# Input projections of a gated linear attention block, two weight jobs at a time, as seven block products with shared operand sums

**Trace summary.** One profiled execution on the slowest core, in us unless ns is written; L12 is line 12 of the kernel. 1 busy time (PEld: TensorE's weight loads), 2 busy tenths in 40 slices (PEclk: granted clock), 3 DMA queues, 4 the chain that ended last, 5 costly groups with the idle time before them and its releaser, 6 DMA issues.

```text
span 3370.6 us, 43537 instructions
## 1 busy us (share of the span) xinstructions
PE 3316.9 (98%) x15738; PEld 2733.5 (81%) x15738; DVE 1938.0 (57%) x2454; ACT 1399.8 (42%) x2422; POOL 1471.0 (44%) x996
## 2 busy tenths in 40 slices
PE   8999999999999999999999999999999999999999
PEld 7778888888888887777888888887888888778887
DVE  6666762854444587784375444457745546535455
ACT  6446660544444436764144445545423324112011
POOL 1121114467777730024346777773534435223340
PEclk9999999999999999999999999999999999999999
DMA  5010012322333331111232233332111111111241
GB/s 217 20 44 17 18 41 100 137 100 100 106 107 119 113 141 41 47 47 70 75 137 99 102 125 113 111 115 108 51 50 62 37 62 50 57 44 62 100 149 63
DMA packets 70968, 283.18 MB, mean 84 GB/s; under 512 B 8048, under 2 KB 12656, under 8 KB 61328
## 3 DMA queue, kind: packets, MB, share of 16 engines
q1 hardware_dynamic: 60176, 236.35, 19.9%
q10 hardware_dynamic: 10624, 44.63, 3.6%
HBM read 249.23 MB, written 30.41 MB: 83 GB/s over the span
## 4 chain that ended last, share of the span: by engine, by line
PE 84%; DVE 6%; issue 3%; ACT 3%; POOL 2%; DMA 0%; ACTq 0%; DVEq 0%; SPq 0%; POOLq 0%
PE G L1062 37%; PE AUX L1469 13%; PE G L1532 10%; PE G L1556 4%; PE G L1805 3%; PE G L1301 2%; PE AUX L1684 2%; PE AUX L1582 2%; PE AUX L1363 2%; POOL slot_lo L890 1%; PE AUX L1430 1%; PE AUX L1353 1%; PE G L1184 1%; PE AUX L1343 1%; PE G L1124 1%
## 5 line engine op out<-in xcount | busy, mean ns | idle before, releaser
L1062 PE MATMUL G<-Hhi,whi 128*128 128x512 f32 x1552 | 631.6, 407 | 7.4 <-DVE Hlo L3062 2.8
L841 POOL CAST whi<-wraw 128x1024 fp32r<-128x1024 f32 (+1 forms) x123 | 135.8, 1104 | 1104.1 <-PE G L1062 593.9
L1062 PE MATMUL G<-Hlo,whi 128*128 128x512 f32 x1552 | 605.6, 390 | 0.0
L1062 PE MATMUL G<-Hhi,wlo 128*128 128x512 f32 x1552 | 605.6, 390 | 0.0
L1062 PEld LDWEIGHTS G<-Hhi,whi 128*128 128x128 f32 x1552 | 292.1, 188 | 74.5 <-issue 7.1
L1062 PEld LDWEIGHTS G<-Hlo,whi 128*128 128x128 f32 x1552 | 292.3, 188 | 62.7 <-issue 5.7
L1062 PEld LDWEIGHTS G<-Hhi,wlo 128*128 128x128 f32 x1552 | 291.8, 188 | 61.9
L843 POOL TENSOR_TENSOR wlo<-wraw,whi 128x1024 fp32r<-128x1024 f32 (+1 forms) x123 | 307.0, 2496 | 9.9
L890 POOL TENSOR_TENSOR slot_lo<-raw_even,slot_hi 128x512 fp32r<-128x512 f32 x156 | 207.9, 1333 | 120.1 <-ACT slot_hi L2189 118.5
L890 POOL TENSOR_TENSOR slot_lo<-raw_odd,slot_hi 128x512 fp32r<-128x512 f32 x156 | 204.6, 1315 | 102.8 <-ACT slot_hi L2189 102.8
L3286 DVE TENSOR_TENSOR X<-G,X 128x1024 f32<-128x1024 f32 x120 | 146.7, 1223 | 142.5 <-PE G L1532 142.5
(11 more groups left out here) (547 smaller groups left out, 8083.5 us busy)
## 6 DMA issues: line engine op xcount, KB each, us to landing
wraw<-wjobs SPq DMA_DIRECT2D x148, 512.0 KB, 3.2
b_hi<-operand_tiles SPq DMA_DIRECT2D x60, 512.0 KB, 6.4
b_lo<-operand_tiles SPq DMA_DIRECT2D x60, 512.0 KB, 7.1
raw_even<-up_units SPq DMA_DIRECT2D x14, 1024.0 KB, 4.8
raw_odd<-up_units SPq DMA_DIRECT2D x14, 1024.0 KB, 4.8
raw_even<-down_units SPq DMA_DIRECT2D x12, 1024.0 KB, 4.7
raw_odd<-down_units SPq DMA_DIRECT2D x12, 1024.0 KB, 4.7
mw_raw<-wjobs SPq DMA_DIRECT2D x16, 512.0 KB, 5.0
```

What stands on the lines that cost most here:

```text
L841: pool.tensor_copy(whi[:, par, 0:kt], wraw[:, par, 0:kt]).then_inc(w_hi, 1)
L1062: mm = pe.matmul(G[:, par if psum is None else psum, cols], w[:, par, k, :], x[:, k, cols], start=(i == 0 and j == 0), stop=(i == kt - 1 a ...
```

**Starting point.**

| | value |
|---|---|
| measured, median of 3 | 3370.66 us |
| span of the profiled execution | 3370.6 us |
| PE (TensorE) busy | 3316.9 us, 98% |
| PEld (weight loads, beside PE) busy | 2733.5 us, 81% |
| DVE (VectorE) busy | 1938.0 us, 57% |
| POOL (GpSimd) busy | 1471.0 us, 44% |
| ACT (ScalarE) busy | 1399.8 us, 42% |
| DMA, mean rate | 84 GB/s |
| chain that ended last, share of PE | 84% |

**Task.**

```python
def _layer(x, w_in, w_alpha_up, b_alpha, gla_norm_g, w_pool_grp, pool_scale,
           b_merge, w_proj_a, w_proj_b, w_out, ln_g, ln_b):
    h = x @ w_in
    q, k, v, gate_a, alpha_low, pool_in, gate_b, merge_logits = jnp.split(h, IN_OFFSETS, axis=-1)
    ...
    o = _gla_chunked(qh, kh, vh, lah)
    o = o * lax.rsqrt(jnp.mean(jnp.square(o), axis=-1, keepdims=True) + EPS_2) * gla_norm_g
    y_a = o.reshape(B, S, GLA_DV).astype(x.dtype) * jax.nn.silu(gate_a)
    y_b = _multiscale_pool(pool_in, w_pool_grp, pool_scale).astype(x.dtype) * jax.nn.silu(gate_b)
    gates = jax.nn.sigmoid(merge_logits + b_merge)
    g_a, g_b = jnp.split(gates, N_BRANCHES, axis=-1)
    merged = g_a * (y_a @ w_proj_a) + g_b * (y_b @ w_proj_b)
    y = merged @ w_out
    return _layernorm(DEEPNORM_ALPHA * x + y, ln_g, ln_b)
```

**Change tried.** Of the 56 jobs the first four stay as they are. The other 52 become 26 units of two jobs. A unit splits its weights (1024 rows x 256 columns) and the activations (1024 x 1024 tokens) in 2 x 2 blocks and forms the four result blocks from seven block products; a product is 4 row tiles x 3 passes = 12 matmuls of 128x512, added to other products in PSUM banks of G. The sums of activation blocks (t1, t2, t4 and the difference t3) are made once, during the first four jobs and at the start of head 0; t4 and the block b21 share one place, and one of the two is loaded from DRAM for each unit in four transfers. For each unit GpSimd makes four sums of weight blocks of 128x512 and seven low parts, ScalarE seven high parts and three or four copies out of PSUM, VectorE the last additions and the scaling. The gated output ya leaves for DRAM after each head and comes back for proj_a. Loops over the heads and groups are unrolled. With what is left out marked by "...", the diff is this:

```diff
 
+UNITS = 5 * KV - 1 + 3 + KV
+GATE_UNIT = UNITS - KV
+USED = 2 * MLP_USES
+T_SUMS = 4 * unit_of(2, 0, 0)
+SUMMED = T_SUMS + 4
+COPIED, READ = copied_to(2, 0, 0), read_to(2, 0, 0)
+HIGHS, LOWS = highs_to(2, 0, 0), tiles_to(2, 0, 0)
+KV_SAVED, KV_IN, T_LOW = 160, 32, 2 * EARLY
+PAIRS, RAWS = 8, (first_raw(2, 0), first_raw(2, 1))
+UNIT_ORDER = (UP_ORDER[1], UP_ORDER[0])
...
+def unit_banks(i):
+
+    return ((0, 2, 1), (3, 2, 1), (0, 2, 3), (1, 2, 3))[i % 4]
+
+
+PART_ENDS = ((14, 23, 33, 43, 53, 63, 73, 84),) + ((10, 21, 31, 42, 52, 63, 73, 84),) * (KV - 1)
+SPAN_PARTS = (2, 2, 2, 1, 2, 2, 2, 1)
+
+
+def products_in(h, phase):
+
+    ends = (0,) + PART_ENDS[h]
+    return [35 * h + p for p in range(21) if ends[phase] < 4 * (p + 1) <= ends[phase + 1]]
+
+
...
+        def pair_operand(name, part, k):
+
+            H = (Hhi, Hlo)[part]
+            if name in ("t1", "t2"):
+                return TX[:, k + (4 if name == "t2" else 0), slice(HALF, S) if (name == "t1") == (part == 0) else slice(0, HALF)]
+            low = name in ("b11", "t3")
+            return H[:, k + (0 if low else 4), slice(0, HALF) if name in ("b11", "b21", "t4") else slice(HALF, S)]
...
+        def staging(i):
+
+            if i >= GATE_UNIT - 3:
+                return (gate_st, ya)[(i - (GATE_UNIT - 3)) % 2]
+            return (ya, gate_st, T, T, T)[i % 5]
+
...
+            def load_pair(i):
+
+                n = unit_job(i)
+                sp.dma_start(pair_raw[i % 2][:], wjobs[n:n + 2].rearrange("a p n -> p a n")).then_inc(down_in[i % 2], 16)
+
+            def load_streamed(i):
+
+                sp.wait_ge(m_used, USED + 7 * i + 2)
+                for half in range(2):
+                    ks = slice(2 * half, 2 * half + 2)
+                    for part in range(2):
+                        sp.dma_start(streamed_tiles(part)[:, ks, :].bitcast(F32), operand_tiles[i % 2, part][:, ks, :])\
+                          .then_inc(up_in[half], 16)
+
...
+            def around_pairs():
+
+                sp.wait_ge(norm_s["lo"], tiles_before("nfin") + KT)
+                for part in range(2):
+                    sp.dma_start(operand_tiles[1, part], streamed_tiles(part).bitcast(F32)).then_inc(kv_saved, 16)
+                sp.wait_ge(w_split, START["gla"] + 4)
+                for par in range(2):
+                    sp.nop().then_inc(w_loaded[par], UNITS * 16)
+                load_pair(0)
+                sp.wait_ge(m_uh, HIGHS + 1)
+                sp.dma_start(operand_tiles[0, 0], t4_out_hi[:].bitcast(F32)).then_inc(kv_saved, 16)
+                sp.wait_ge(early_lo, T_LOW + 2)
+                for n in range(2):
+                    sp.dma_start(operand_tiles[0, 1][:, 2 * n:2 * n + 2, :], t4_out_lo[n][:].bitcast(F32)).then_inc(kv_saved, 16)
+                sp.wait_ge(job_done, START["gla"] + 4)
+                load_pair(1)
+                sp.wait_ge(kv_saved, KV_SAVED + 80)
+                for i in range(UNITS):
+                    load_streamed(i)
+                    if i + 2 < UNITS:
+                        sp.wait_ge(m_lo, USED + 7 * (i + 1))
+                        load_pair(i + 2)
+                    if i == GATE_UNIT + 1:
+                        sp.wait_ge(p_mm, KV)
+                        sp.wait_ge(kv_in, KV_IN + KV * 16)
+                        for h in range(KV):
+                            sp.dma_start(ya_raw[:, 2 * h:2 * h + 2, :], ya_tiles[h]).then_inc(kv_in, 16)
+                    if i == UNITS - 2:
...
+            pool.wait_ge(x_saved, 16 + 64)
+            pool.wait_ge(norm_s["lo"], tiles_before("nfin") + KT)
+            total(x11, x11, x12, ALU.subtract)
+            total(x12, x22_, x12, ALU.subtract)
+            split(START["gla"] + 2, START["gla"] // 2 + 1, 0, True)
+            pool.wait_ge(m_sum, T_SUMS + 2)
+            total(x22_, x22_, x11, ALU.add)
+            pool.wait_ge(m_sum, T_SUMS + 3)
+            total(x21, x21, x22_, ALU.subtract)
+            split(START["gla"] + 3, START["gla"] // 2 + 1, 1, True)
+            pool.wait_ge(m_sum, T_SUMS + 4)
+            pool.wait_ge(m_uh, HIGHS + 1)
+            for n in range(2):
+                pool.tensor_tensor(t4_out_lo[n][:], X[:, 4 + 2 * n:6 + 2 * n, 0:HALF], t4_out_hi[:, 2 * n:2 * n + 2, :],
+                                   ALU.subtract).then_inc(early_lo, 1)
+            pool.wait_ge(m_uh, HIGHS + 2)
+            pool.tensor_tensor(TX[:, 4:8, HALF:S], x22_, TX[:, 4:8, 0:HALF], ALU.subtract).then_inc(early_lo, 1)
...
+            def pair_low(n):
+
+                i, j = n // 7, n % 7
+                name = order_of(i)[j]
+                a11, a12, a21, a22 = (pair_block(i, x) for x in ("a11", "a12", "s3", "a22"))
+                if j == 0:
+                    pool.wait_ge(down_in[i % 2], (PAIRS + i // 2 + 1) * 16)
+                    pool.wait_ge(m_lo, USED + n)
+                    pool.tensor_tensor(pair_s1[:], a21, a22, ALU.add).then_inc(m_sum, 1)
+                    pool.tensor_tensor(a21, a11, a21, ALU.subtract).then_inc(m_sum, 1)
+                pool.wait_ge(m_hi, USED + n + 1)
+                pool.tensor_tensor(cell_lo[n % 3][:], pair_block(i, FACTORS[name][0]), cell_hi[n % 3][:], ALU.subtract)\
+                    .then_inc(m_lo, 1)
+                if name == "p1":
+                    pool.wait_ge(m_lo, USED + n + 1)
+                    pool.wait_ge(m_sum, SUMMED + 4 * i + 2)
+                    pool.tensor_tensor(a11, pair_s1[:], a11, ALU.subtract).then_inc(m_sum, 1)
+                elif name == "p6":
+                    pool.wait_ge(m_lo, USED + n + 1)
+                    pool.tensor_tensor(a11, a11, a12, ALU.subtract).then_inc(m_sum, 1)
...
+            def pair_ahead(n):
+
+                if n + 3 < 7 * UNITS:
+                    pair_low(n + 3)
+
+            def decayed(h, step):
+
+                pool.wait_ge(g_exp, h * (STEPS + 1) + step)
+                pool.wait_ge(g_w, h * STEPS + min(step, STEPS))
+                pool.tensor_tensor(dq[:], gq[:], decs[step % 2][:], ALU.mult).then_inc(g_dq, 1)
+
+            for n in range(3):
+                pair_low(n)
+            for h in range(KV):
+                for phase in range(STEPS):
+                    decayed(h, phase + 1 if phase < LEVELS else STEPS + 1)
+                    for n in products_in(h, phase):
...
+                    pair_ahead(n)
+            for n in range(7 * (GATE_UNIT - 3), 7 * UNITS):
+                pair_ahead(n)
+            pool.nop().then_inc(w_hi, 2 * UNITS)
+            pool.nop().then_inc(w_split, 2 * UNITS)
+            for par in range(2):
+                n = START["proj_a"] + par
...
 
-                        for q in range(first, last_part):
-                            if not (last and q >= 128):
-                                next_part(q % 16, h * HEAD_JOBS + (START["gla"] + 4 + q // 16), q // 16 % 2, shift, eng="dve")
-
+                        for q in range(140 * h + first, min(140 * h + last_part, 28 * (GATE_UNIT - 3))):
+                            pair_part(q)
+
+                    ends = PART_ENDS[h]
                     weights(0)
                     turn_values(h, 0)
-                    parts(0, 8)
+                    parts(0, 7)
                     turn_values(h, 1)
-                    parts(8, 12)
...
+            def pair_part(q):
+
+                i, j, k = q // 28, q % 28 // 4, q % 4
+                n, first = 7 * i + j, i % 2 == 0
+                name = order_of(i)[j]
+                weight, x = FACTORS[name]
+                a, d, e = unit_banks(i)
+                bank = {"p1": a, "p6": a, "p7": a, "p5": d, "p3": d, "p2": e, "p4": a if first else e}[name]
+                start = name in ("p1", "p5", "p2") or (name == "p4" and not first)
+                copied, left = copies_before(i), copies_before(i - 1)
+                if k == 0:
+                    if name == "p1":
+                        if i < 2:
+                            pe.wait_ge(evac["dve"], BASE["gla"]["dve"] + 5 + i)
+                        elif first:
+                            pe.wait_ge(c_row[1], i - 1)
+                        else:
+                            pe.wait_ge(m_exit, READ + left)
+                    elif j == 1:
+                        if i:
+                            pe.wait_ge(m_exit, READ + left + (2 if first else 1))
+                    elif name == "p6":
+                        pe.wait_ge(m_x, COPIED + copied + 1)
+                    elif name == "p5":
+                        if i:
+                            pe.wait_ge(m_exit, READ + left + 3)
+                        else:
+                            pe.wait_ge(evac["dve"], BASE["gla"]["dve"] + 6)
+                    elif name == "p7":
+                        pe.wait_ge(m_x, COPIED + copied + (2 if first else 3))
+                    elif name == "p3":
+                        pe.wait_ge(m_x, COPIED + copied + (3 if first else 4))
+                    elif name == "p4":
+                        pe.wait_ge(m_exit, READ + copied + 2)
```

(176 more changed lines are left out.)

319 lines of the change are left out of this document (217 added, 102 removed).

**Estimate beforehand.** The prediction took TensorE to bound the kernel where the change acts: 3370.7 - 121.7 us for 312 removed matmuls + 15 us of added waits = 3264 us, with a range of 3250 to 3292 us.

**After the run.** Change in run time: +1.2%.

The changed kernel takes 3412.28 us (median of 4 runs, 3409.3 to 3416.15), the kernel before 3370.39 us in the same comparison: a ratio of 1.0122, with a 95% interval of 1.0109 to 1.0134. It is 42 us slower, where 107 us less were forecast.

The account below looks back on a forecast made before the run.

Parts of the forecast that it names:

- 15 us lost by waits: Estimated TensorE latency: 8 us on the four heads, 3 us at the start of the units, 4 us at the end.
- The size of the gain: On the path that sets the end: 312 matmuls removed at 0.390 us each, worth 121.7 us.
- the judgement that GpSimd has room: In a unit of 32.8 us, GpSimd's eleven operations take 14.6 us; with decays it stays below its MLP load.
- The comparison with the MLP: In the MLP the same block products keep TensorE busy 99.87 of 100.00 us beside 75.04 us of GpSimd.
- latency in copies and exits from PSUM: Seven products share few banks, so TensorE waits for a copy or an exit every 4.7 us.
- The number of matmuls that go: 52 jobs of 48 are 2496 matmuls, 26 units of 84 are 2184, so 312 go.
- The prediction's own way to the other side: Fixed order of decays and products: TensorE waits 0.8 us per each of 182 products, 146 us, giving 3395 us; slower: chance 0.05.

**Why the prediction was wrong.**

The prediction said 3264 us: 121.7 us won by 312 fewer matmuls, 15 us lost by waits. Measured were 3412 us against 3370.

In what follows a unit is two weight jobs done as seven block products, 84 matmuls; a low part is what is left of a float32 block when its high part is taken off; a decay is an operation of 128x1024 on GpSimd or VectorE that makes or applies the decay factors of one step of a head's attention; scaling is VectorE's multiplication of a finished row by the row norm.

**Main cause.** The change gives GpSimd so much more work in the four attention heads (113 us of busy time in a head, where it was 61) that this and the work of VectorE on SBUF just about fill the time that the matmuls of a head leave, because the two engines shut each other out while both read SBUF. So TensorE waits for GpSimd's low parts and decays. With GpSimd's weight sums and low parts cut to 8 of 512 columns the changed kernel took 3332.5 us, 80 us less, and a head 127 us in place of 143. With GpSimd untouched and only VectorE's scaling of rows moved from two operands in SBUF to one in SBUF and one in PSUM it took 3379.9 us, 32 us less.

**The size of the gain was wrong.** The prediction priced a matmul at its busy time, 0.390 us. But matmuls overlap: in the timeline one starts every 0.227 us. The numbers that the prediction had gave it away: 411 matmuls in 80.00 us cannot take 0.39 us each, one behind the other. The 312 are worth 312 x 0.227 = 70.8 us, not 121.7. The kernel before without these matmuls, and without anything else of the change, took 3309.05 us, 61 us less. So even a perfect change would have missed the forecast. The Trainium skill says on the page "Perfetto Trace Analysis", section "Identifying the Most-Contended Engine", that TensorE's busy share is not a good measure of how close a kernel is to roofline, because pipelined instructions look smaller in the trace. That its shown times mislead holds here too, but the other way round: a matmul is shown longer, with 0.39 us, than the 0.227 us that it costs.

**From the same number came the judgement that GpSimd has room, and it was the worse error.** A unit was taken to last 84 x 0.390 = 32.8 us, with 14.6 us of GpSimd in it. It lasts 84 x 0.227 = 19.1 us. In a head (5 units) GpSimd has 55 operations of 128x512, which take 1.28 us when VectorE does nothing that reads two operands from SBUF, and 8 decays at 2.40 us: 55 x 1.28 + 8 x 2.40 = 90 us. VectorE's operations with both operands in SBUF, at 1.22 us for 1024 columns, come to about 36 us: 16 of them for the decays, 19.5 us, 5 units of 2.1 us of scaling, and about 6 us at the head's end. Together that is 126 us, and a head without waits takes 125. Neither engine is full (in a head of the kernel after, 143 us, GpSimd is busy for 113 and VectorE for 89), but what they share has no slack. Both sums are estimates from the shortest durations in the trace, and 126 against 125 shows no excess, only that nothing is left over for waiting on one another. With the sums narrow (20 operations of GpSimd in a head) or the low parts narrow (35 operations) a head gave back 13 us, with 10.7 us of scaling on VectorE narrow 10 us. The first two end at 130 us, near the floor of 125.

That they exclude each other is visible at a single place, by the timelines of VectorE and of GpSimd in the kernel after:

```profile
2477.34 1.69 DVE L3931 TENSOR_TENSOR gate_st<-T,rstd 128x1024 f32<-128x1024 f32 x1
2479.40 1.32 DVE L3931 TENSOR_TENSOR gate_st<-T,rstd 128x512 f32<-128x512 f32 x1 [0.37 <-PE G L1986]
2480.64 0.68 DVE L3931 TENSOR_TENSOR gate_st<-G,rstd 128x512 f32<-128x512 f32 x1
...
2477.90 2.27 POOL L1159 TENSOR_TENSOR pair_s<-pair_raw 128x512 f32<-128x512 f32 x1
2480.13 1.71 POOL L1160 TENSOR_TENSOR pair_raw<-pair_raw 128x512 f32<-128x512 f32 x1
2481.80 1.26 POOL L1162 TENSOR_TENSOR cell_lo<-pair_raw,cell_hi 128x512 fp32r<-128x512 f32 x1
2483.14 1.29 POOL L1167 TENSOR_TENSOR pair_raw<-pair_s,pair_raw 128x512 f32<-128x512 f32 x1
```

The sum on GpSimd starts at 2477.90 inside VectorE's scaling and takes 2.27 us; VectorE's next half row, 512 columns, starts inside that sum and takes 1.32 us; the second sum takes 1.71. Once VectorE has an operand in PSUM or nothing to do, GpSimd is back at 1.26 and 1.29 us. TensorE stood until 2483.21 for this low part. Of the 105 low parts that start from 2490 to 2920 us, the 43 with no such operation of VectorE beside them took 1.28 us on average, the 57 that overlapped one by 0.3 us or more 1.84 us. The Trainium skill states the rule on the page "SBUF — State Buffer", section "Who interferes with whom": a VectorE instruction with two SBUF inputs contends with a GpSimd instruction that reads SBUF, and one with at most one SBUF input, outside the two-port modes, does not. The trace agrees: 128x512 on VectorE with one operand in PSUM took 677 to 678 ns in all four cases of one row, while 8 columns with both in SBUF took up to 1533 ns.

**What stays open of the cause.** The high part of a product comes from ScalarE, its low part from GpSimd, and there are only three places for them; the high part of a summed block waits for GpSimd's sum as well. In the kernel after, 95.9 us of GpSimd's idle time from 2400 to 2960 us end with a high part of ScalarE, so GpSimd did not run without a pause. Narrow sums and low parts free GpSimd and shorten this chain at once, so no run says how much of the 80 us is the one and how much the other. Moving the operand to PSUM leaves every operation of GpSimd and this chain as they are, so its 32 us are put down to VectorE's reads of SBUF.

**The comparison with the MLP misled.** There the same block products keep TensorE busy beside 75 of 100 us of GpSimd. But VectorE's operations there read PSUM as one operand for the most part (the largest group is `X<-G,X`), and GpSimd's low parts take 1333 ns, against 1614 in the heads. In a head the decays come on top, on both engines and with both operands in SBUF. That this is the difference between the two stages was read from the rows; no run tested it.

**The waits were put at 15 us and were 79 us more than before, and they cost more than their length.** The prediction expected latency in copies and exits from PSUM; those are 4.6 us for ScalarE's copies and 12 us for VectorE's additions. GpSimd's are 50 us. Behind most of the longer waits the granted clock falls to half, as the profile's rows show: 0.57 from 2484 to 2488 us, behind a wait of 3.02 us, where the kernel before has 1.00 in all of this stretch. Behind one of 2.90 us, which ended at 2857.54, it stayed at 1.00.

```profile
2484.00:2488.00 4.00, 4.00 (x12) 3.18 (x11) 0.00 (x0) 1.86 (x3) 3.92 (x4) 0.57 0.00 0
2488.00:2492.00 4.00, 4.00 (x22) 3.35 (x21) 0.48 (x1) 3.49 (x5) 1.55 (x2) 1.00 0.01 4
```

About 103 matmuls of 128x512 start at the lower clock, 0.43 us apart in place of 0.227; by an estimate from these distances that costs 103 x 0.20 = 21 us. Against the profiled execution of the kernel without the 312 matmuls (3306.1 us), that of the changed kernel (3414.3 us) is 108.2 us longer with as many matmuls, 15426: TensorE is idle for 71.7 us more and shown busy for 36.5 us more. The 21 us of clock are part of the 36.5; the other 15 were not taken apart.

**Where the 108 us lie** between these two executions: 20 us before the first decayed product of head 0 (2408.4 against 2388.3 us), 67 us from there to the last head's first state update, 18 us from that to proj_a, 2 us behind it. Most of the heads' part is accounted for by the runs above: with sums and low parts narrow a head takes 127 us. The 20 us at the start are read from the trace only: GpSimd makes the sums of the activation blocks, up to 10.3 us for two of them, before it comes to the first unit, and TensorE waits 5.3 us for the first low part; it waits 5.5 us for the second, whose high part stood on ScalarE behind a wait of 19.05 us for VectorE's first decay. The 9.9 us in front of proj_a are VectorE's low parts of ya, which stand in its list ahead of the last exit. No run took either away, and both are still there in the fastest variant, 3332.5 us.

**What held.** The number of matmuls that go, and that they lie on the path. The prediction's own way to the other side, a wait per product, is also how it ended. Its reason was only half of it: it named engines that serve decays and products in a fixed order, and the runs that kept this order on GpSimd and only took work or an SBUF operand away gave back 32 to 80 us. That way was given 0.8 us per product and a chance of 0.05; measured are 3412 - 3309 = 103 us over 182 products, 0.57 us. With the gain at the 61 us that were measured, 0.34 us per product is enough to make the change slower.

**What to carry to other kernels.**

Price a removed matmul by the distance from start to start in the timeline, or by the number of matmuls in a busy stretch, and never by its shown duration; the same distance says how much time the other engines have. Before work is given to GpSimd, add to its own time that of VectorE's operations with both operands in SBUF, because the two take turns; the sum, not the busy share of either, has to fit beside the matmuls with room to spare: here 126 us beside 125 cost 18 us per head. An operand in PSUM takes a VectorE operation out of that sum, which was worth 32 us here.

**What the runs showed of the hardware.**

- The exclusion works both ways, and how long an operation is held does not follow from its own size: 8 columns on VectorE with both operands in SBUF took 602 to 1533 ns in one row, a low part of 128x512 on GpSimd 1252 to 3241 ns over the kernel.
- A removed wait of TensorE gives back more than itself, since the clock comes back too: with the weight sums narrow TensorE's waits from 2310 to 3200 us fell from 83 to 45 us, by 38, the time at the lower clock in this stretch from 65 to 31 us, and the time of the kernel by 51 us.
